# Three later quarters of an encoder layer run from one table of half ticks, with down-projection passes set between the output-projection tiles

**Profiler page.** One profiled execution on the slowest core, in us unless ns is written; L12 is line 12 of the kernel. 1 busy time (PEld: TensorE's weight loads), 2 busy tenths in 40 slices (PEclk: granted clock), 3 DMA queues, 4 the chain that ended last, 5 costly groups with the idle time before them and its releaser, 6 DMA issues.

```text
span 2146.7 us, 47222 instructions; the slowest of 8 cores (2113.5 to 2146.7 us)
## 1 busy us (share of the span) xinstructions
PE 1650.7 (77%) x16564; PEld 853.1 (40%) x16774; DVE 1116.8 (52%) x1994; ACT 1462.9 (68%) x1747; POOL 354.2 (17%) x307
## 2 busy tenths in 40 slices
PE   1666657588776779779889788899878998976655
PEld 1555445355444436333334343334333333433222
DVE  2667665415555320558742656662355774256763
ACT  1777765477887878676767678788868878763320
POOL 2236555016425000200000210000030000011000
PEclk9887878598888776989999989999989999998978
DMA  9943430586986205312236212114511223532336
GB/s 220 216 137 105 146 104 12 89 128 110 166 155 169 80 2 171 116 56 74 70 101 195 100 46 60 55 60 146 179 60 50 70 64 101 178 112 96 92 113 191
DMA packets 131895, 235.83 MB, mean 110 GB/s; under 512 B 18320, under 2 KB 75440, under 8 KB 130644
## 3 DMA queue, kind: packets, MB, share of 16 engines
q1 hardware_dynamic: 111364, 186.08, 28.6%
q0 software_dynamic: 20304, 46.71, 11.7%
HBM read 236.41 MB, written 34.09 MB: 126 GB/s over the span
## 4 chain that ended last, share of the span: by engine, by line
PE 48%; DVE 20%; ACT 11%; issue 10%; DMA 5%; POOL 2%; SPq 2%; DVEq 1%; POOLq 0%; ACTq 0%
PE ps L1013 12%; PE ps L1000 11%; PE ps L1267 8%; PE ps L1289 6%; ACT arena L2050 5%; DMA arena<-x_rot 3%; DVE arena L1824 2%; DVE arena L1826 2%; DVE arena L1835 2%; ACT arena L1945 2%; PE ps L1202 2%; PE ps L1065 1%; PE ps L907 1%; PE ps L892 1%; PE ps L959 1%
## 5 line engine op out<-in xcount | busy, mean ns | idle before, releaser
L2050 ACT ACTIVATE arena<-ps 128x1024 bf16<-128x1024 f32 x1024 | 1027.5, 1029 | 294.3 <-PE ps L1000 263.6
L1000 PE MATMUL ps<-arena 64*128 64x512 bf16 x2048 | 435.0, 419 | 138.2 <-ACT arena L2050 136.0
L1013 PE MATMUL ps<-arena 128*128 128x65 bf16 x8192 | 461.2, 202 | 38.7 <-DVE arena L1534 24.7
L1013 PEld LDWEIGHTS ps<-arena 128*128 128x128 bf16 x8192 | 331.6, 102 | 304.6 <-issue 304.2
L1267 PE MATMUL ps<-arena 128*128 128x512 bf16 x1308 | 360.8, 390 | 38.2 <-DVE arena L1826 27.0
L1000 PEld LDWEIGHTS ps<-arena 64*128 64x128 bf16 x2048 | 105.0, 94 | 464.6 <-issue 448.7
L1289 PE MATMUL ps<-arena 128*128 128x512 bf16 x653 | 177.6, 387 | 36.7 <-DVE arena L1835 23.4
L848 POOL DMA_DIRECT2D out<-arena x16 | 8.8, 547 | 1052.0 <-DVE arena L1879 1052.0
L1267 PEld LDWEIGHTS ps<-arena 128*128 128x128 bf16 x1408 | 113.6, 100 | 122.9 <-issue 55.0
L1826 DVE SCALAR_TENSOR_TENSOR arena<-ps,arena 128x510 f32<-128x510 f32 x176 | 131.8, 749 | 18.7 <-DVE arena L1824 0.5
L1824 DVE SCALAR_TENSOR_TENSOR arena<-ps,arena 128x511 f32<-128x511 f32 x176 | 131.9, 750 | 18.3
(11 more groups left out here) (146 smaller groups left out, 1894.2 us busy)
## 6 DMA issues: line engine op xcount, KB each, us to landing
arena<-wup_s SPq DMA_DIRECT2D x220, 256.0 KB, 2.7
arena<-wdn_s SPq DMA_DIRECT2D x176, 256.0 KB, 3.1
arena<-x_rot SPq DMA_DIRECT2D x32, 1024.0 KB, 10.7
wup_s<-w_up_p POOLq DMA_DIRECT2D x4, 2816.0 KB, 28.2
arena<-w_dn_p SPq DMA_DIRECT2D x22, 512.0 KB, 4.4
arena<-w_ada_p POOLq DMA_DIRECT2D x8, 1024.0 KB, 12.3
arena<-x_rot SPq DMA_DIRECT2D x16, 512.0 KB, 3.8
x_s<-arena POOLq DMA_DIRECT2D x16, 512.0 KB, 2.9
```

Source lines behind the costliest of these rows:

```text
L1000: mm = e.matmul(ps[:, 2 * (G % 2) + kv, :], lhsT=kT[hp, kt * 128:(kt + 1) * 128], rhs=qT[hp, qb, :], start=True, stop=True)
L1013: mm = e.matmul(ps[:, 4 + kv, j * 65:(j + 1) * 65], lhsT=P[G % NP][:, kv, j * 128:(j + 1) * 128], rhs=Vx[:, kt, kv, :], start=(kt == 0 and ...
L2050: e.activation(out=P[G % NP], in_=ps[:, 2 * (G % 2):2 * (G % 2) + 2, :], func=AF.Exp, scale=0.125).then_inc(S("exp_rdy"), 1)
```

**Old kernel.**

- time, median of 3 runs: 2142.93 us (2140.22 to 2145.99)
- the profiled execution's own time: 2148.28 us
- its span on the slowest core, core 0: 2146.7 us
- busy: TensorE, VectorE, ScalarE, GpSimd: 1650.7, 1116.8, 1462.9, 354.2 us
- TensorE busy, granted clock, 1000 to 1100 us: 86.40 us, 0.97
- the same, 1200 to 1300 us: 78.79 us, 0.92
- the same, 1800 to 1900 us: 94.52 us, 0.98
- the same, 1900 to 2000 us: 64.05 us, 0.90
- ScalarE busy in these four stretches: 72.10, 76.87, 81.86, 38.55 us

**Computes.**

```python
u = adaln_modulate(x, shift1, scale1)
q, k, v, glu = jnp.split(u @ w_in[l], split_cols, axis=-1)
...
attn = gqa_attention(q, k, v)            # 8 query heads, 2 kv heads, 8192 keys
...
h = depthwise_conv(a * jax.nn.sigmoid(g), conv_dw_w[l], conv_dw_b[l])   # width 31
...
mixed = jnp.concatenate([attn, h], axis=-1) @ w_o[l]
x = layer_norm(ALPHA * x + gate1 * mixed, ln1_g[l], ln1_b[l])
u = adaln_modulate(x, shift2, scale2)
hf = depthwise_conv(u @ w_up[l], ffn_dw_w[l], ffn_dw_b[l])              # width 3
val, gt = jnp.split(hf, 2, axis=-1)
ffn = (jax.nn.gelu(gt, approximate=False) * val) @ w_down[l]
x = layer_norm(ALPHA * x + gate2 * ffn, ln2_g[l], ln2_b[l])
```

**Patch.** A function `later_quarters` writes one table for the three later windows and the rest behind them, and every engine walks it. Entries have weights (0.5, 1, idle 0.3), and the table is spread by weight over 768 items. A down-projection pass of a quarter stands between the output-projection tiles of the next one, followed by the transposes of that tile. Behind each gelu nine entries are put in a row. The last pass of quarter 2 comes after the attention. The transposed tile is now taken out of PSUM in eight pieces by VectorE alone, where two wide pieces each went to VectorE and ScalarE in turn. The gelu stands one unit later, and VectorE's product with the gate (`gated`) runs one channel later than its convolution. The two buffers of the second operand, `vb`, stay two. The normalised rows `u2n` and the second sum `yd` get buffers of their own; the weight ring has 7 slots in place of 8, and the residual rows of the first norm one buffer in place of two. The halo's 44 small products are split by batch.

```diff
-NRING = 8
+NRING = 7
...
+def later_quarters():
+    at, weight, runs = {}, [], set()
+    def put(h, kind, *args):
+        at.setdefault((kind, h), []).append(args)
+    def half(w8, *piece):
+        if piece:
+            put(len(weight), *piece)
+        weight.append(w8)
+    def idle(n):
+        for _ in range(n):
+            half(0.3)
+    def aT(w, t):
+        half(0.5, "aT", w, t)
+        put(len(weight), "aTx", w, t)
+    def wo(w, t):
+        for hf in range(2):
+            for part in range(4):
+                half(1, "wo", w, t, hf, part)
+            put(len(weight) - 1, "ln1h", w, t, hf)
+        h = len(weight)
+        put(h, "xl", w, t)
+        put(h + 3, "rs1", w, t)
+        put(h + 3, "ln1o", w, t)
+        put(h + 8, "rs2", w, t)
+        put(h + 8, "u2n", w, t)
+    def uT(w, t):
+        half(1, "uT", w, t)
+    def upx(b):
+        for n in [n for n in range(44) if UNITS[n][1] == b]:
+            half(1, "upx", n)
+        put(len(weight) - 1, "cx", b)
+    def up(w):
+        for n in range(44):
+            ch, b, is_gate = UNITS[n]
+            for q in range(4):
+                half(1, "up", w, n, q)
+            put(len(weight) - 1, "conv3", w, n)
+            if not is_gate and ch == BATCHES[b][0] + 1:
+                put(len(weight), "gelu", w, b)
+                runs.add(len(weight))
+    def dn(w, p):
+        tp, hf = divmod(p, 2)
+        put(len(weight), "xd", w, p)
+        for i in range(11):
+            for k in range(2):
+                half(1, "dn", w, p, i, k)
+        h = len(weight)
+        for k in range(2):
+            put(h - 1, "dnh", w, 2 * tp + k, hf)
+            if hf == 1:
+                put(h + 5, "rs3", w, 2 * tp + k)
+                put(h + 5, "ln2o", w, 2 * tp + k)
+                put(h + 6, "st", w, 2 * tp + k)
+    aT(0, 0)
+    idle(1)
+    wo(4, 0)
+    wo(0, 0)
+    aT(0, 1)
+    idle(1)
+    wo(0, 1)
+    aT(0, 2)
+    uT(4, 0)
+    idle(1)
+    upx(0)
+    uT(0, 0)
+    wo(0, 2)
+    aT(0, 3)
+    upx(1)
+    uT(0, 1)
+    wo(0, 3)
+    upx(2)
+    uT(0, 2)
+    uT(0, 3)
+    idle(2)
+    up(0)
+    for k in range(3):
+        aT(k + 1, 0)
+        idle(1)
+        for j in range(3):
+            wo(k + 1, j)
+            if j < 2:
+                aT(k + 1, j + 1)
+            idle(1)
+            dn(k, j)
+            idle(1)
+            uT(k + 1, j)
+            if j == 2:
+                end = len(weight)
+                aT(k + 1, 3)
+            idle(1)
+        wo(k + 1, 3)
+        idle(1)
+        dn(k, 3)
+        idle(1)
+        uT(k + 1, 3)
+        idle(2)
+        up(k + 1)
+    for p in range(4):
+        dn(3, p)
+    idle(8)
+    plan, done, run, w0, total = [], 0, 0, 0.0, sum(weight[:end])
+    for s in range(768):
+        more = 2 if s % 64 == 63 else 0
+        while done < end and (w0 + weight[done] <= total * (s + 1) / 768 + 0.01 or run > 0 or more > 0):
+            if done in runs:
+                run = 9
+            w0 += weight[done]
+            done += 1
+            run -= 1 if run else 0
+            more -= 1 if more else 0
+        plan.append(done)
+    assert plan[-1] == end, (plan[-1], end)
+    return at, plan, end, len(weight)
...
-        u2n = GT.rearrange("p a b -> p (a b)")[:, 0:4096].rearrange("p (a b) -> p a b", a=4)
+        u2n = [AR.alloc([1024], BF16) for _ in range(2)]
         u2T = AR.alloc([8, 512], BF16)
+        yd = [AR.alloc([1024], F32) for _ in range(2)]
...
-        xr = [AR.alloc([1024], F32) for _ in range(2)]
+        xr = AR.alloc([1024], F32)
+        xd = [AR.alloc([512], F32) for _ in range(2)]
...
-            def load_x(src, rows):
-                n = xi[0]
-                if n >= 2:
-                    e.wait_ge(S("xr_free"), n - 1)
-                e.dma_start(out=xr[n % 2][0:rows, :], in_=src).then_inc(S(f"xr_in{n % 2}"), 16)
-                xi[0] += 1
...
+            def load_xr(i):
+                if i >= 1:
+                    e.wait_ge(S("xr_free"), i)
+                if i == 0:
+                    e.dma_start(out=xr[0:2, :], in_=x_ext[15:17, :]).then_inc(S("xr_in"), 16)
+                elif i <= 16:
+                    e.dma_start(out=xr, in_=x_rot[128 * (i - 1):128 * i, :]).then_inc(S("xr_in"), 16)
...
+            def wo_uT(w, t):
+                u = USE[("uT", w, t)]
+                i = x_tile(w, t)
                 rows = 2 if w == 4 else 128
-                base = 0 if w == 4 else 1 + 4 * w
-                if w < 4:
-                    wo_aT(w, 0)
-                yield
-                yield
-                for t in range(n):
-                    for q in range(4):
-                        if q == 0 and t + 1 < n and (w, t) != (3, 2):
-                            wo_aT(w, t + 1)
-                        if q == 0 and (w, t) == (3, 3):
-                            wo_aT(w, t)
-                        for half in range(2):
-                            wo_mm(w, t, q // 2, 2 * (q % 2) + half)
-                            yield
-                for q in range(8):
-                    yield
-                for kp in range(4):
-                    u = USE[("uT", w, kp)]
-                    if kp == 0:
-                        e.wait_ge(S("u2n_rdy"), base + n)
-                    bk = take(u)
-                    for kk in range(2):
-                        kc = 2 * kp + kk
-                        for t in range(n):
-                            mm = e.transpose(psb(bk)[:, kk * 512 + t * 128:kk * 512 + t * 128 + rows], u2n[:rows, t, kc * 128:(kc + 1) * 128], ident[:rows, :rows])
-                    mm.then_inc(S("pe_f"), 1)
...
+                if k == 0:
+                    if p == 0:
+                        e.wait_ge(S("gt_rdy"), NFC * w + 2 * i + 2)
+                    ring_wait(r)
...
-            for w in range(1, 3):
-                window(w, 2 * ffn_ticks(w - 1), ffn(w - 1))
-            last = ffn(3)
-            window(3, 2 * (ffn_ticks(2) + EARLY), itertools.chain(ffn(2), itertools.islice(last, 2 * EARLY)))
-            for _ in last:
-                pass
...
+            done = 0
+            for s in range(768):
+                att(256 + s)
+                while done < PLAN[s]:
+                    filler(done)
+                    done += 1
+            for h in range(LQ_END, LQ_N):
...
                 filled(u)
-                for kk in range(2):
-                    kc = 2 * kp + kk
-                    dd = e.tensor_scalar(out=u2T[:, kc, :n], in0=psb(bank(u))[:, kk * 512:kk * 512 + n], scalar1=mcol(M_SC2P + kc), scalar2=mcol(M_SH2 + kc),
+                for kc in range(8):
+                    dst = u2x[:, kc, :] if w == 4 else u2T[:, kc, t * 128:(t + 1) * 128]
+                    dd = e.tensor_scalar(out=dst, in0=psb(bank(u))[:, kc * 128:kc * 128 + n], scalar1=mcol(M_SC2P + kc), scalar2=mcol(M_SH2 + kc),
                                          op0=ALU.mult, op1=ALU.add)
-                    if kk == 0:
+                    if kc < 7:
                         mine(dd)
                 dd.then_inc(S(bank_sem(u)), 1)
...
                 e.wait_ge(S(bank_sem(u)), bank_count(u))
+                if cc > lo:
+                    gated(w, b, cc - 1)
+                if cc == BATCHES[b][1] - 1:
+                    gated(w, b, cc)
+            def gated(w, b, cc):
                 e.wait_ge(S("gelu_rdy"), 3 * w + b + 1)
-                e.tensor_tensor(out=GT[:, cc, :], in0=a, in1=gates[:, cc - lo, :], op=ALU.mult).then_inc(S("gt_rdy"), 1)
+                e.tensor_tensor(out=GT[:, cc, :], in0=vb[cc % 2], in1=gates[:, cc - BATCHES[b][0], :], op=ALU.mult).then_inc(S("gt_rdy"), 1)
...
-                    yield
+                cc = ch % NFC
+                if is_gate:
+                    dst = gates[:, cc - BATCHES[b][0], :]
+                    if b >= 1:
+                        e.wait_ge(S("gt_rdy"), NFC * w + BATCHES[b][0])
+                else:
+                    dst = vb[cc % 2]
+                    if cc >= 2:
+                        e.wait_ge(S("gt_rdy"), NFC * w + cc - 1)
+                e.activation(out=dst, in_=ps[:, bank(u), :], func=AF.Identity, scale=vcol(V_FW + 88 + ch), bias=vcol(V_FB + ch)).then_inc(S("tap2"), 1)
+            def gelu(w, b):
+                lo, hi = BATCHES[b]
+                e.wait_ge(S("cv3"), NFC * w + hi)
...
-                    if not is_gate and ch == BATCHES[b][0]:
-                        lo, hi = BATCHES[b]
-                        e.wait_ge(S("cv3"), NFC * w + hi)
-                        e.activation(out=gates[:, 0:hi - lo, :], in_=gates[:, 0:hi - lo, :], func=AF.Gelu).then_inc(S("gelu_rdy"), 1)
```

More of the change, by code:

```diff
@@ L169, in number_uses, with later @@
+LQ, PLAN, LQ_END, LQ_N = later_quarters()
+def later(kind, h):
+    return LQ.get((kind, h), ())
 def number_uses():
@@ L192, in number_uses @@
                 put(kind, c, t)
-    for w in (4, 0, 1, 2, 3):
-        n = 1 if w == 4 else 4
-        if w < 4:
-            put("aT", w, 0)
-        for t in range(n):
```

(280 more changed lines are left out.)

325 lines of the change are left out of this document (54 added, 271 removed).

**Predicted.** In the three later attention quarters time was TensorE's work plus its holes. Terms of -27, -24 and -12 there, with +14, -6 and +3 in the last quarter, sum to -52: 2091 us, range 2060 to 2128.

**Effect.** Faster: a run takes 1.3% less time than it did.

The changed kernel takes 2115.23 us (median of 4 runs), the kernel before beside it 2141.57 us: a ratio of 0.9865 (95% interval 0.9831 to 0.9899), about 28 us faster. A median counts every run, while a ratio leaves out the slower ones in which a whole die shows a lower granted clock (one run of the changed kernel took 2167.29 us at 0.83 on one die and 0.88 on the other), so a ratio can differ a little from the quotient of two medians. The profiled execution's slowest core is now core 4, with a span of 2116.0 us; before it was core 0.

What follows compares the result with a forecast made beforehand.

Steps and rivals of the forecast that it cites:

- the side: Whole kernel: faster than the kernel before, chance 0.84; within 0.3% 0.07, slower 0.09.
- The later attention windows: Three later quarters of attention, about 860 to 1935 us: fewer holes in TensorE's work, -27, -24 and -12 us.
- the order of the passes: First layer norm: down-projection passes behind output-projection tiles remove most of 58 us square-root waits, half reaching TensorE, -24 us.
- the gelu's: Later attention quarters: nine half ticks behind each gelu cover most of it, 3 us for each of nine, -27 us.
- strongest way to the other side: Attention windows: filler bursts wait for VectorE to free one of two banks, exponentials slip, nothing won; 2160 us, slower 0.09.
- The second tap: Last quarter: ScalarE's tap gets its buffer late over some 19 channels, +14 us; products no longer wait for gelu, -6.
- The pass moved behind the attention: One quarter 2 down-projection pass, 44 matmuls, leaves the windows for the layer-norm hole at the end, -12 us.
- The last passes: Last quarter: a weight ring of seven instead of eight lengthens the last passes' weight waits, +3 us.
- The transposes in small pieces: Small transposes of the output-projection tiles: left at zero.

**Why the kernel became faster, and by half of what was forecast.**

The forecast was 2091 us, a gain of 52; the kernel measured 2115.2, a gain of about 28. The range of 2060 to 2128 and the side were right. The later attention windows were to win 63 us and the rest to lose 11. On one core the windows won 31.6, and what follows them lost 5.5.

**The main cause of the gain is the order of the passes, with each tile's transposes behind a pass.** With the down-projection passes of a quarter taken from between the next quarter's output-projection tiles and put ahead of them, the transposes one tile behind, some idle entries added and everything else of the change kept, the kernel took 2141.6 us, ratio 0.9993 (0.9971 to 1.0014) to the kernel before: the gain was gone. The forecast gave this -24 us, and 26 is what its removal cost. Its mechanism was that the square roots of the first layer norm hold up ScalarE, and through it TensorE. These waits did fall, from 55.9 to 7.0 us, and TensorE's waits for an exponential outside the gelus fell from 43.5 us in the kernel before to 3.7 in the changed kernel without any row behind a gelu. But with the order put back they did not return in that form: TensorE stood 33.6 us in nine waits for the normalised rows instead, at transposes that had stood behind all four tiles in the kernel before and had waited 6.8 us there. So the 26 us are the price of that one arrangement, the old one was not rebuilt inside the new table, and that the number falls so close to 24 is in part luck. By these waits, what the order buys is work for TensorE while a tile's whole layer norm runs on three other engines.

**The step that failed is the gelu's.** The forecast gave -27 us to the nine half ticks behind each gelu, 3 us for each of nine, taking it that TensorE could run them while ScalarE was busy. It can run eight. The ninth starts a third up-projection unit, which needs one of two banks; the convolution that frees it waits on VectorE behind a product, and the product waits for the gelu. TensorE stood 3.9 to 5.4 us at that entry of each of the nine rows, 42.9 in all, and ScalarE 47.5 us after it. The saving and this cost cancel: without any row the kernel took 2106.8 us, ratio 0.9811 (0.9767 to 0.9855), no slower than with nine. One entry less settles it: with eight in a row it took 2068.7 us, ratio 0.9651 (0.9625 to 0.9677), 46 us under the changed kernel, and ScalarE's wait after the gelus fell from 47.5 to 0.3 us. So one entry cost the change more than it won in all. Against the kernel without a row, eight entries are worth 38 us, more than the 27 that the forecast gave to nine: the idea was right and the row too long. The forecast had this very wait as its strongest way to the other side (bursts waiting for VectorE to free a bank), but as a loss of everything, and put nothing for it in the sum. It could have been counted: the row holds two units and a quarter, and the gate's product is queued ahead of the third convolution.

The Trainium skill, on its page Perfetto Trace Analysis, section Tensor Engine Instruction (MATMUL, LD_WEIGHTS), says that ScalarE, VectorE and GpSimd take their queues strictly in order; this trace agrees for VectorE, where the convolution began only after the 0.69 us product that the gelu's end released. The Trainium skill, on its page ScalarE: Activation LUTs, section What ACT_TABLE_LOAD costs, puts a load of a function table at about 1283 ns whichever set it is, and a drain of about 1380 ns beside it. The loads around each gelu here are 1283 ns; the drain does not show, since at the gelu looked at the load starts at 1002.09 us, 0.02 us after the last exponential's end, and the gelu at 1003.38.

**The second tap was sized right.** The forecast had the product one channel later at +14 us, because the last quarter's second tap then gets one of two buffers too late, and -6 for no longer waiting at the gelu. The stretch of second taps grew from 116.4 to 126.1 us. With a third buffer there it was 112.0: the missing buffer costs 14.1 us and the later product alone saves 4.4. The waits agree: VectorE's for the tap grew from 4.4 to 17.6 us, and the products' for a gelu fell from 6.0 to 0.8. The kernel with the third buffer took 2098.9 us, 16 less.

**The pass moved behind the attention** was to take 12 us out of the windows and cost little. From the last exponential to the first second tap it is 41.0 us where it was 37.2, so it costs about 4. What it gives the windows was not tried by itself.

**The last passes** were to lose 3 us to a ring of seven slots. TensorE's waits for their weights did grow on one core, from 4.3 to 8.4 us, but the stretch from the last second tap to the last weight became 7.0 us shorter, because a pass now starts on the products that are ready: the first matmul of the last quarter's down-projection is at 2036.3 us, 17 us ahead of the last second tap. Before it was at 2075.0, 7 us behind it, after a wait of 20.2 us for the last product. The forecast left this out. The ring's size was not tried by itself, so how much of the 4.1 us is due to it stays open, as does what the even spread alone is worth. The transposes in small pieces, which the forecast left at nothing, were not tried either; TensorE's waits for VectorE's copies of them grew from 2.5 to 13.7 us in the windows.

**What to carry to other kernels.**

A burst of work that is to fill another engine's pause must be counted in the buffers it needs, and must end before the first entry whose buffer is freed by something that waits for that pause; one entry too many can cost as much as the burst wins. When a consumer is moved one step later to take it off a wait, the buffers it reads need one more as well. And two stages that each leave one engine idle for a chain on the others are worth putting between each other, whatever wait the profile names for that chain.

**What was not expected of the hardware.**

In the changed kernel each hole that a ninth entry left in TensorE's work was followed by a stretch at a lower clock. Four stretches of the changed kernel around one gelu, whose ninth entry TensorE reaches at the end of the second (stretch, length, busy us and count by engine, then the granted clock, DMA share, GB/s):

```profile
1001.00:1006.40 5.40, 4.29 (x26) 1.67 (x22) 2.45 (x5) 5.33 (x3) 0.00 (x0) 1.00 0.29 99
1006.40:1010.30 3.90, 0.03 (x1) 0.06 (x2) 3.14 (x6) 0.17 (x1) 0.00 (x0) 1.00 0.22 67
1010.30:1017.80 7.50, 6.54 (x55) 3.05 (x56) 3.83 (x7) 6.15 (x6) 0.00 (x0) 0.54 0.00 0
1017.80:1030.00 12.20, 12.20 (x134) 5.20 (x132) 7.14 (x14) 10.68 (x12) 0.00 (x0) 1.00 0.16 44
```

TensorE was busy 0.03 of 3.90 us, and in the 7.5 us after that the granted clock was 0.54 of full speed, most of it at the lower level of 1.2 GHz, where 1.00 is 2.4 GHz; a pair of score matmuls took 0.57 to 0.61 us where it takes 0.39 at 1.00. Behind all nine holes, of 3.9 to 5.4 us, stretches of 7.0 to 7.7 us had 0.50 to 0.72. With eight entries in a row the hole at this gelu is 1.58 us, and the stretch behind it:

```profile
995.40:1002.00 6.60, 6.55 (x68) 3.11 (x68) 3.83 (x7) 6.08 (x7) 0.00 (x0) 0.79 0.01 2
```

Stretches of 7.5 to 8.0 us behind its nine gelus had 0.57 to 0.79, but for one at 1.00. How much of the 46 us that the ninth entry cost is due to the clock was not tried. At the lower level items without filler came every 1.10 us (scores at 1015.05, 1016.15 and 1017.24 us), and in the stretch at 1.00 every 0.92 us. An estimate from these: six such items at each of nine gelus lose some 10 us, and the kernel with eight entries, whose clock also fell at eight of nine, loses part of that as well.
